# Two bare B blocks instead of four, a later dt series and a split emptying of the banks in a hybrid decoder layer

## The edit

The order of the blocks, the point from which rounding runs ahead, the step numbers of the first stages, and the steps at which a split slab's four banks are copied out and convolved are changed. `BARE` = 2 split blocks stand in front, and the 108 light blocks are spread over the other 38 split ones (two or three before each). Rounding four steps ahead begins with the fifth split step. The dt stages move to later steps. ScalarE copies two banks one step behind the slab's end and two at three steps behind, in place of all four at one step behind.

```diff
-PER_SPLIT = 3
+BARE = 2
@@ the order of the blocks
-_bare = KT * WIDE // SLOT
-BLOCKS.extend(_split[:_bare])
-for _n, _b in enumerate(_split[_bare:]):
-    BLOCKS.extend(_light[PER_SPLIT * _n:PER_SPLIT * (_n + 1)])
+BLOCKS.extend(_split[:BARE])
+_spread = len(_split) - BARE
+for _n, _b in enumerate(_split[BARE:]):
+    BLOCKS.extend(_light[len(_light) * _n // _spread:len(_light) * (_n + 1) // _spread])
     BLOCKS.append(_b)
@@ at which step a split step is rounded
-    _lead = LEAD if _s > LAST["slab", SPLIT_SLABS[0]] else 0
+    _lead = LEAD if _k > 2 * BARE else 0
@@ AFTER_START: the steps of the first stages
-    x_to_back=2, dt_bias=2, dt_exponentials=3, dt_ratio=3, dt_series=3, dt_series_end=4, dt_steps=5, fold_rows=9,
-    conv_rows=6, dt_turned=7, dt_per_token=8, dt_sums=8, decay_to_end=9, dt_per_channel=9,
+    x_to_back=2, dt_bias=4, dt_exponentials=5, dt_ratio=6, dt_series=6, dt_series_end=9, dt_steps=9, fold_rows=13,
+    conv_rows=14, dt_turned=12, dt_per_token=13, dt_sums=18, decay_to_end=19, dt_per_channel=20,
     place_pool_rows=14)
@@ plan(): the banks of a split slab
-            put("act", begin["end"] + 1, "evacuate", n, t)
-            put("dve", begin["end"] + 2 + 2 * t, "convolve", n, t)
-        put("pool", begin["end"] + 3, "save_rows", n)
+            put("act", begin["end"] + (1, 1, 3, 3)[t], "evacuate", n, t)
+            put("dve", begin["end"] + (2, 3, 5, 6)[t], "convolve", n, t)
+        put("pool", begin["end"] + 4, "save_rows", n)
```

More of the change, by code:

```diff
@@ L108 @@
 _light = [b for part in LIGHT_ORDER for b in _slabs(*part)]
-_bare = KT * WIDE // SLOT
-BLOCKS.extend(_split[:_bare])
-for _n, _b in enumerate(_split[_bare:]):
-    BLOCKS.extend(_light[PER_SPLIT * _n:PER_SPLIT * (_n + 1)])
+BLOCKS.extend(_split[:BARE])
+_spread = len(_split) - BARE
+for _n, _b in enumerate(_split[BARE:]):
+    BLOCKS.extend(_light[len(_light) * _n // _spread:len(_light) * (_n + 1) // _spread])
     BLOCKS.append(_b)
-assert len(_light) == PER_SPLIT * (len(_split) - _bare)
 _behind = len(SLOTS)
```

## What the kernel has to compute

```python
proj = x @ w_in                       # (tokens, 2048) @ (2048, z | xBC | dt | pool | gate)
z, xbc, dt_raw, pool_in, gate_raw = jnp.split(proj, IN_SPLITS, axis=-1)
xbc, new_conv = causal_dwconv(xbc, s_conv, conv_w, conv_b)   # width 4, then silu
xs, bm, cm = jnp.split(jax.nn.silu(xbc), (D_INNER, D_INNER + N_GROUPS * D_STATE), axis=-1)
dt = jax.nn.softplus(dt_raw + dt_bias)
y, new_ssm = ssd_scan(xs, dt, -jnp.exp(a_log), bm, cm, s_ssm)
y = gated_rmsnorm(y + d_skip * xs, z, norm_w)
mix = (sigmoid(gate_A) * (y @ w_br) + sigmoid(gate_B) * pool_mix(pool_in)) @ w_out
x1 = layer_norm(ALPHA * x + mix)
x2 = layer_norm(ALPHA * x1 + (silu(hg) * hv) @ w_down)       # h = conv(x1 @ w_up)
```

## The kernel as it stood

| what | value |
|---|---|
| time, three runs | 1036.49, 1053.46, 1054.68 us (median 1053.46) |
| profiled execution, its own time | 1041.2 us |
| its span, slowest core | 1039.3 us (all cores 1028.3 to 1039.3) |
| granted TensorE clock, mean by core | 0.976 to 0.987 |
| busy: PE, DVE, ACT, POOL | 80%, 29%, 23%, 28% |
| weight-load side of TensorE (PEld) | 42% |
| DMA, whole span | 335.87 MB, mean 323 GB/s |
| chain that ended last | PE 51%, DMA 43%, DVE 2%, issue 2% |

### Profiler output for the unedited kernel

One profiled execution on the slowest core, in us unless ns is written; L12 is line 12 of the kernel. 1 busy time (PEld: TensorE's weight loads), 2 busy tenths in 40 slices (PEclk: granted clock), 3 DMA queues, 4 the chain that ended last, 5 costly groups with the idle time before them and its releaser, 6 DMA issues.

```text
span 1039.3 us, 13724 instructions; the slowest of 8 cores (1028.3 to 1039.3 us)
## 1 busy us (share of the span) xinstructions
PE 835.0 (80%) x5638; PEld 432.8 (42%) x5638; DVE 301.9 (29%) x594; ACT 240.5 (23%) x378; POOL 294.1 (28%) x456
## 2 busy tenths in 40 slices
PE   8898999999999999999998657666666666666564
PEld 6765566666666666666653112111111111111111
DVE  5641545454544154545444021000000000000012
ACT  4131534343424242445331011000000000000000
POOL 2126362535452345252511002222222222200000
PEclk9899999999999999999999998999999999999998
DMA  9899999999999999999999999999999999999997
GB/s 280 267 287 327 333 332 327 310 316 312 315 320 322 335 335 322 337 326 321 302 309 334 337 332 335 341 338 331 337 337 338 340 334 338 333 332 323 326 331 269
DMA packets 47663, 335.87 MB, mean 323 GB/s; under 512 B 5296, under 2 KB 6384, under 8 KB 8048
## 3 DMA queue, kind: packets, MB, share of 16 engines
q1 hardware_dynamic: 47600, 334.98, 97.5%
HBM read 329.90 MB, written 5.06 MB: 322 GB/s over the span
## 4 chain that ended last, share of the span: by engine, by line
PE 51%; DMA 43%; DVE 2%; issue 2%; POOL 1%; ACT 1%; SPq 1%; ACTq 0%; DVEq 0%
DMA w_raw<-in_weights 43%; PE acc L677 24%; PE grp L688 8%; PE grp L689 7%; PE grp L690 7%; PE turned L709 2%; PE ssd L796 1%; PE ssd L766 1%; PE ssd L786 1%; PE ssd L733 0%; PE ssd L758 0%; DVE w_low L990 0%; PE ssd L751 0%; DVE dt_steps L1020 0%; POOL w_low L1311 0%
## 5 line engine op out<-in xcount | busy, mean ns | idle before, releaser
L677 PE MATMUL acc<-w_raw,x 128*36 128x512 f32 (+1 forms) x704 | 169.0, 595 | 93.5 <-DMA w_raw<-in_weights 89.1
L688 PE MATMUL grp<-x_pack,w_high 128*128 128x258 f32 x640 | 188.1, 294 | 10.4 <-DVE w_low L990 9.5
L689 PE MATMUL grp<-x_pack,w_high 128*128 128x258 f32 x640 | 183.9, 287 | 0.0
L690 PE MATMUL grp<-x_pack,w_low 128*128 128x258 f32 x640 | 182.0, 284 | 0.0
L1311 POOL TENSOR_TENSOR w_low<-w_raw,w_high 128x384 fp32r<-128x384 f32 x81 | 109.1, 1356 | 245.9 <-ACT w_high L844 245.7
L677 PE MATMUL acc<-w_raw,x_back 128*50 128x512 f32 x704 | 163.0, 600 | 0.1
L688 PEld LDWEIGHTS grp<-x_pack,w_high 128*128 128x128 f32 x640 | 122.5, 191 | 35.8 <-issue 20.7
L677 PE MATMUL acc<-w_raw,hidden 128*36 128x512 f32 x344 | 84.7, 599 | 50.1 <-DMA w_raw<-in_weights 50.1
L690 PEld LDWEIGHTS grp<-x_pack,w_low 128*128 128x128 f32 x640 | 124.1, 194 | 0.0
L689 PEld LDWEIGHTS grp<-x_pack,w_high 128*128 128x128 f32 x640 | 123.3, 193 | 0.0
L677 PEld LDWEIGHTS acc<-w_raw,x 128*36 128x36 f32 x704 | 34.0, 113 | 210.2 <-DMA w_raw<-in_weights 160.5
(11 more groups left out here) (209 smaller groups left out, 730.1 us busy)
## 6 DMA issues: line engine op xcount, KB each, us to landing
w_raw<-in_weights SPq DMA_DIRECT2D x306, 1024.0 KB, 15.6
w_raw<-in_weights SPq DMA_DIRECT2D x3, 768.0 KB, 19.7
x_raw<-in_x SPq DMA_DIRECT2D x4, 516.0 KB, 9.5
state_s<-in_state SPq DMA_DIRECT2D x1, 2048.0 KB, 15.5
out_ssm_p<-state_p SPq DMA_DIRECT2D x1, 2048.0 KB, 19.9
out_ssm_s<-state_s SPq DMA_DIRECT2D x1, 2048.0 KB, 21.3
w_raw<-in_weights SPq DMA_DIRECT2D x2, 512.0 KB, 11.6
constants<-in_constants SPq DMA_DIRECT2D x1, 396.0 KB, 16.2
```

What stands on the lines that cost most here:

```text
L677: ins = pe.matmul(acc_of(n)[at:at + slab_tokens(n), 0:cols], standing(kind, i, k), raw[:, place_of(s), j * cols:(j + 1) * cols], start=k < ...
L688: pe.matmul(out, whi[:, SPLITS[s] % HIGHS, c], x_pack[:, k, 0, :], start=first, stop=False)
L689: pe.matmul(out, whi[:, SPLITS[s] % HIGHS, c], x_pack[:, k, 1, :], start=False, stop=False)
L690: ins = pe.matmul(out, wlo[:, place_of(s), c], x_pack[:, k, 0, :], start=False, stop=last)
```

## Expected

The front was taken as bound by low parts on VectorE, then TensorE, and from about 550 us by the weight stream alone. Of 8.3 us idle about 4 remain: 1039 less 4 is 1035 us, range 1024 to 1051.

## Timing with the edit

Run time went down by 1.5%.

| | kernel before | changed kernel |
|---|---|---|
| time in the shared comparison | 1036.49 and 1036.80 us | 1019.84 to 1022.58 us, median 1021.12 |
| ratio, 95% interval | | 0.9851 [0.9827, 0.9874] |
| the same on another chip | 1030.59 to 1033.06 us | 1019.08 to 1024.43 us; ratio 0.9899 [0.9852, 0.9947] |
| span of the profiled execution, slowest core | 1039.3 us | 1019.1 us (all cores 1013.1 to 1019.1) |
| busy PE, DVE, ACT, POOL | 80%, 29%, 23%, 28% | 82%, 29%, 24%, 28% |

A forecast was written before the change was run, and what follows sets the result against it.

The forecast's parts named there:

- the new order of the bank copies moves no wait that TensorE has: Bank copies of the split slabs: their new order was taken to move no TensorE wait, so no gain was counted.
- TensorE was 97% busy in the mixed part: From 100 to 550 us: TensorE is 97% busy, waits for no weights, and must still do the postponed 4.2 us.
- within 2%: Whole kernel: time within 2% of before, chance 0.85; faster by over 2% had 0.10, slower by over 2% 0.05.
- The front: Start of the kernel: of 8.3 us of idle weight stream, about 4 us remain as gain after postponed TensorE work.
- 8.3 us in which the weight stream had idled: DMA from 40 to 70 us: 3.5 + 3.1 us idle to 60 us and 1.6 us more, 8.3 us in sum.
- the 9 us of dt work and low clock: Chain of waits at the front: about 6.8 us of dt work and 2.2 us of low clock, 9 us in all.
- TensorE would then wait for weights: Front: 11.8 us of TensorE work against 12.5 us for 4 MB of weights, so the first groups wait for DMA.
- The put-off split work: At the sixteenth block: one split block fewer and one light more done, 6 - 1.8 = 4.2 us of TensorE work postponed.
- The strongest way to the other side: Ten slabs: two bank copies behind a rounding waiting for weights start each up to 2 us late; time 1058 us.

## Looking back

### Why the prediction was wrong in size, point by point

**The main cause.** In the mixed part of the kernel, where split and light blocks alternate, up to about 526 us, TensorE is the bound, and it stood still for 10.4 us, nearly all of it in seven gaps of 1.4 to 1.8 us: the turn of a light slab waited for ScalarE's copy of that slab, which stood in ScalarE's order behind four bank copies of a split slab (213.24 to about 216.3 us at one of the places) while the turn was due at 215.8 us. With only the bank copies changed to two before and two behind the slab copy, the gaps fell to 0.6 us, the stretch from the 32nd weight transfer (early in the mixed part) to the 156th (its end) took 395.3 us for 405.5, and the kernel's median was 1021.68 us for 1031.22 on the same chip (ratio 0.9876). With all four banks behind the slab copy the gaps fell to 0.7 us and the stretch took 395.2 us. With only the dt stages moved the gaps stayed at 10.4 us and the stretch at 405.7. The whole change ended the mixed part 13.6 us earlier: 6.9 us are idle time gone from the mixed part, 4.7 us idle time and low clock gone from the front, and 2.0 us are in neither.

This agrees with the Trainium skill, "PSUM — Partial Sum Buffer", section "Engine vs sequencer instructions": "ScalarE/VectorE/GpSimdE queues are strict FIFO." The trace shows it: ScalarE was idle for 2.48 us waiting for the split block's end, while the slab copy, whose own slab had ended two steps earlier, stood behind it. The Trainium skill, "Perfetto Trace Analysis", section "Optimization Strategy", names the same gap repeated on the engine that should be saturated as a sign, and offers too few buffers as a cause; here seven such gaps had another, the order on the engine that releases them: no run had more buffers, and the gaps went.

**The step that failed** was that the new order of the bank copies moves no wait that TensorE has: a term put at nothing, with no reason beside it. That TensorE was 97% busy in the mixed part and waited for no weights was true, and no reason to stop. From 200 to 250 us TensorE was busy for 48.61 of 50 us, 1.39 us short, and seven such gaps are nearly all the idle time that this part had. The list of waits had it as one line, 10.4 us, released by "issue". Nor did the weight stream stand in the way: it was 0.97 busy at 314 GB/s in that stretch, and with only the bank copies changed, and the gaps closed, it gave 332 GB/s at 0.98. The chance of 0.85 for "within 2%" covered what came, but by luck: the forecast gain of 4 us was to come from the front alone.

**The front** (two bare blocks in place of four, the light blocks spread, the dt stages later) was forecast at about 4 us, out of 8.3 us in which the weight stream had idled. The dt series did hold up the fourth low part and did cost clock: with the dt stages alone moved, idle time fell by 4.3 us and the low clock by 6.8 us, and the mixed part ended 7.6 us earlier. That is more than 4, nearly the 9 us of dt work and low clock that the prediction had read from the chain of waits. With the whole front, and the bank copies as before, 3.2 us of idle time and 3.4 us of low clock (1.7 us of work) went from the front: 4.9 us, close to the forecast. That TensorE would then wait for weights came true (in the changed kernel 5.28 us from 63 us on, and 2.0 us before that). But this order also moved the slab copies against the bank copies and took 4.8 us of the turns' gaps, so that the front alone ended the mixed part 10.8 us earlier. The forecast had not looked for that.

**The put-off split work** was real, and twice the size: the prediction counted one split block fewer, 6 - 1.8 = 4.2 us, at the sixteenth block; at the 25th there are two fewer, and TensorE's work from the 32nd transfer to the 156th rose from 395.1 to 403.7 us, by 8.6. So the 32nd transfer is 15.3 us ahead, and the 61st only 10.0. Beside the bank copies alone the whole change is 12.2 us ahead at the 32nd transfer and gives back 9.0 us of put-off work and 2.9 us of new idle time in the mixed part (3.5 us for 0.6): next to nothing of the front is left. The new idle time comes of slabs that no longer end in step and meet new neighbours. One gap of 1.27 us at 221 us, where the slab copy has two bank copies and a rounding ahead of it, is such a one.

**The strongest way to the other side** was that two bank copies stand behind a rounding that waits for weights, up to 2 us in each of ten slabs. (Its 1058 us do not come out of its terms: 1035 and ten times 2 make 1055.) It happened once visibly, in the first slab: the rounding started at 65.83 us, when its weights had come, and the two banks were empty at 68.3 us, when TensorE started. The weights themselves were late there. In the ten slabs it cost nowhere near 2 us each: TensorE's waits for bank copies from 110 to 520 us are 1.2 us in one place.

**What is left.** Behind the mixed part the same blocks stream with the same plan. The transfers from the 175th to the last took 428.4 us in the trace of before, 425.2 in that of the changed kernel and 421.8 to 423.9 in the others; the changed kernel itself took 425.2 and 422.7 us in its two traces, so a spread of 2.5 us comes with the execution or the chip. The 3.2 us between before and changed are of that size, and they are part of why the spans of the two profiles differ by 20.2 us and the times by 15.5. Of the 13.6 us at the end of the mixed part 2.0 are in neither idle time nor clock as counted here; the ends of matmuls are modelled, so short gaps may be undercounted, but no run settles that.

### What to carry to other kernels

On a bound engine a busy share of 97% is a list of gaps still to be explained: look for the ones that repeat, and where the profile names no releaser, take the wait from the code and look at what stands ahead of the releasing instruction on its own engine. An operation that others wait for belongs ahead of those that only free a buffer for later; here two copies moved by two steps ended the mixed part within 0.4 us of the whole change. Parts of a change that act on one bound do not add, and moving the order of work also shifts which periodic stages collide, so compare each part alone at the end of the stage it acts in.

### What the runs showed of the hardware

A change of ScalarE's function table cost 1.28 us and nothing behind it: in the changed kernel the load at 216.36 us followed an operation that ended at 216.34, and the next operation started at 217.65 us.

The low clock came back with the longer pauses at the front. In the changed kernel matmuls took 0.21 to 0.22 us from 68.4 to 74.1 us, behind TensorE's wait of 5.28 us; the granted clock was 0.50 there, so of the two levels, 1.2 and 2.4 GHz, it was the lower. They had taken as long from 33.3 to 39.3 us in the kernel before, behind a wait of 5.1 us. Waits of 1.73 and 3.23 us in the kernel before and of 2.02 us in the changed one were followed by the low clock too, one of 2.29 us with the dt stages alone moved was not, nor was one of 1.25 us at 117 us. No gap of 1.4 to 1.8 us before a turn in the mixed part brought the clock down: in both kernels it is 1.00 in all stretches from 120 to 550 us.
